# State-space decay rows fetched by DRAM-copy transfers, their mask added by VectorE, and the output matmuls of two heads issued side by side

## The diff under test

The rows of cumulative sums no longer go through PE. POOL writes the sums of all heads once to DRAM (`cs_dram`), and for each group fetches them back with four transfers that read the same rows for all 128 partitions, into `cs_rows` (four heads in each half q: 4 x 256 and 4 x 128 columns). The transfers for the next group are issued within the turn, as soon as ACT has read the fourth and the eighth head's rows. DVE adds the mask (`tri`, now float32) in place for four heads at once, at steps 15 and 25, on the blocks that need it. ACT's exponentials read `cs_rows` from SBUF instead of the PSUM bank. PE drops `sums_of_head`; the outputs of two heads are now four matmuls in a row at steps 26, 30, 34 and 38 (`y_of_heads`), into the two partition halves of a bank, with two banks and two pairs of weight buffers (`mt`, `mt_b`) in turns. The selector, the bf16 constants, the splitting of the sums and the 16 gathering transfers go away.

```diff
+            cs_dram = nc.dram_tensor("cs_dram", (HEADS, T), F32, kind="Internal").ap()
+            pool.wait_ge(dt_step, 17)
+            pool.dma_start(cs_dram, cs[:]).then_inc(cs_kept, 16)
+            pool.wait_ge(cs_kept, 16)
+            def spread_rows(i, q):
+                src = cs_dram[bass.ds(i * HPG + 4 * q, 4), :].partition_broadcast(P)
+                pool.dma_start(cs_rows[:, 4 * q:4 * q + 4, 0:T], src).then_inc(rows_in[q], 16)
+                pool.dma_start(cs_rows[:, 4 * q:4 * q + 4, T:3 * P], src[:, :, P:T]).then_inc(rows_in[q], 16)
...
             with pool.Fori(1, GROUPS) as i:
                 pool.wait_ge(misc_ready, i * MISC_S + (MISC_Q - MISC_S + 7))
                 stage_attention(i)
-                pool.wait_ge(y_mm, i * HPG)
+                for q in range(2):
+                    pool.wait_ge(dec_done, i * HPG + (4 * q + 4 - HPG))
+                    spread_rows(i, q)
                 stage_ssd(i)
...
             def decays(i, r):
-                act.wait_ge(sums_ready, i * HPG + (r + 1))
+                if r == 0:
+                    act.wait_ge(staged_ssd, i + 1)
+                if r % 4 == 0:
+                    act.wait_ge(rows_masked, i * 2 + (r // 4 + 1))
                 if r >= 2:
                     act.wait_ge(mt_done, i * HPG + (r - 1))
-                act.activation(dec[:, r % 2, 0:T], sums[:, 0:T], ACT.Exp, bias=ncs_st[:, 0, r:r + 1])
+                act.activation(dec[:, r % 2, 0:T], cs_rows[:, r, 0:T], ACT.Exp, bias=ncs_st[:, 0, r:r + 1])
...
+            def mask_rows(i, q):
+                dve.wait_ge(rows_in[q], i * 32 + 32)
+                blocks = cs_rows[:, 4 * q:4 * q + 4, :].rearrange("p r (n c) -> p r n c", n=3)[:, :, 0:3:2, :]
+                mask = tri[:].rearrange("p (r n c) -> p r n c", r=1, n=1).to_broadcast([P, 4, 2, P])
+                dve.tensor_tensor(blocks, blocks, mask, ALU.add).then_inc(rows_masked, 1)
...
+                    if j in (15, 25):
+                        mask_rows(i, j // 25)
...
-            def sums_of_head(i, r):
-                if r == 0:
-                    pe.wait_ge(staged_ssd, i + 1)
-                else:
-                    pe.wait_ge(dec_done, i * HPG + r)
-                mm(sums[:, 0:T], sel[:, r, :], cs_st[:])
-                mm(sums[:, T:3 * P], sel[:, r, :], cs_st[:, P:T], False)
-                mm(sums[:, 0:P], ident_b[:], tri_b[:], False)
-                mm(sums[:, T:3 * P], ident_b[:], tri_b[:], False).then_inc(sums_ready, 1)
-            def y_of_head(i, r):
...
+            def y_of_heads(i, q):
+                pe.wait_ge(mt_done, i * HPG + (2 * q + 2))
+                if q % 2 == 0:
+                    pe.wait_ge(misc_read, i * MISC_S + (MISC_Q + 8 + q // 2))
+                if q >= 2:
+                    pe.wait_ge(y_out, i * 4 + (q - 1))
+                weights = (mt, mt_b)[q % 2]
+                for s, c, at in ((0, 0, 0), (1, T, P)):
+                    for r in range(2):
+                        head = HEAD * (2 * q + r)
+                        last = mm(y_ps[q % 2][64 * r:64 * r + 64, at:T], xdt[:, s, head:head + HEAD],
+                                  weights[:, r, c:c + T - at], s == 0)
+                last.then_inc(y_mm, 1)
...
-                        if 21 <= j < 37 and j % 2 == 1:
-                            sums_of_head(i, (j - 21) // 2)
-                        if 24 <= j < 40 and j % 2 == 0:
-                            y_of_head(i, (j - 24) // 2)
+                        if j in (26, 30, 34, 38):
+                            y_of_heads(i, (j - 26) // 4)
```

More of the change, by code:

```diff
@@ L143, in build @@
         ones, at = place("ones", [P, P], F32, at)
-        ident_b, at = place("ident_b", [P, P], BF16, at)
-        tri_b, at = place("tri_b", [P, P], BF16, at)
+        tri, at = place("tri", [P, P], F32, at)
         eps, at = place("eps", [P, 8], F32, at)
+        mt_b, _ = place("mt_b", [P, 2, 3 * P], F32, at)
         sq, at = place("sq", [P, 2, T], F32, at)
@@ L185, in build @@
         v_tok, at = place("v_tok", [P, KVH, T], F32, at)
-        sel, at = place("sel", [16, HPG, P], F32R, at)
-        cs_g, at = place("cs_g", [16, GROUPS, T], F32R, at)
+        cs_rows, at = place("cs_rows", [P, HPG, 3 * P], F32, at)
         dw_tok, at = place("dw_tok", [P, 2, P], F32, at)
@@ L224, in build @@
         bank = [ctx.enter_context(nc.psum_tensor(f"bank{b}", [P, 512], F32)) for b in range(8)]
-        misc, sums, y_ps = bank[5], bank[6], bank[7]
+        misc, y_ps = bank[5], bank[6:8]
         raw_in = [sem(f"raw_in{s}") for s in range(4)]
@@ L232, in build @@
         x_in = [sem("x_in0"), sem("x_in1")]
-        par_in, small_in, skip_in, cs_in, x_again_in = (sem(n) for n in (
-            "par_in", "small_in", "skip_in", "cs_in", "x_again_in"))
+        par_in, small_in, skip_in, cs_kept, x_again_in = (sem(n) for n in (
+            "par_in", "small_in", "skip_in", "cs_kept", "x_again_in"))
+        rows_in, rows_masked = [sem("rows_in0"), sem("rows_in1")], sem("rows_masked")
         consts, skip_rows, par_mm, par_out, par_half = (sem(n) for n in (
@@ L242, in build @@
         tap_first, taps, tanhs, silus = sem("tap_first"), sem("taps"), sem("tanhs"), sem("silus")
-        sums_ready, dec_done, mt_done, y_mm, y_out = (sem(n) for n in (
-            "sums_ready", "dec_done", "mt_done", "y_mm", "y_out"))
+        dec_done, mt_done, y_mm, y_out = (sem(n) for n in ("dec_done", "mt_done", "y_mm", "y_out"))
         gated, sq_done, sq_added, rms_done, rstd_done = (sem(n) for n in (
@@ L361, in _ @@
             link, linked = links.link, links.linked
-            sel_f, _ = place("sel_f", [16, HPG, P], F32, RO)
             pool.memset(ident[:], 0.0)
             pool.memset(ones[:], 1.0)
-            pool.memset(tri_b[:], 0.0)
-            pool.memset(sel_f[:], 0.0)
+            pool.memset(tri[:], 0.0)
             pool.memset(eps[:, 0:1], EPS)
@@ L372, in _ @@
                                pattern=[[-1, P]], channel_multiplier=1)
[L373 to L389, removed]
+            pool.affine_select(out=tri[:], in_=tri[:], compare_op=ALU.is_ge, fill=NONE, base=0,
+                               pattern=[[1, P]], channel_multiplier=-1).then_inc(consts, 1)
+            cs_dram = nc.dram_tensor("cs_dram", (HEADS, T), F32, kind="Internal").ap()
[6 more added lines that the diff above has]
+                pool.dma_start(cs_rows[:, 4 * q:4 * q + 4, T:3 * P], src[:, :, P:T]).then_inc(rows_in[q], 16)
             def stage_attention(i):
@@ L401, in stage_ssd @@
                     pool.tensor_copy(dt_st[:, s, :], at(dw_tok))
-                    pool.tensor_copy(ncs_st[:, s, :], at(ncs_tok))
-                src = tile_of(cs_g, i)
-                pool.tensor_copy(cs_st[:], src.bitcast(F32)).then_inc(staged_ssd, 1)
+                    last = pool.tensor_copy(ncs_st[:, s, :], at(ncs_tok))
+                last.then_inc(staged_ssd, 1)
+            for q in range(2):
+                spread_rows(0, q)
             pool.wait_ge(tile_out, 20)
             stage_attention(0)
-            pool.wait_ge(cs_in, 16 * 16)
             stage_ssd(0)
@@ L576, in decays @@
             def decays(i, r):
-                act.wait_ge(sums_ready, i * HPG + (r + 1))
+                if r == 0:
+                    act.wait_ge(staged_ssd, i + 1)
+                if r % 4 == 0:
+                    act.wait_ge(rows_masked, i * 2 + (r // 4 + 1))
                 if r >= 2:
                     act.wait_ge(mt_done, i * HPG + (r - 1))
-                act.activation(dec[:, r % 2, 0:T], sums[:, 0:T], ACT.Exp, bias=ncs_st[:, 0, r:r + 1])
-                act.activation(dec[:, r % 2, T:3 * P], sums[:, T:3 * P], ACT.Exp,
+                act.activation(dec[:, r % 2, 0:T], cs_rows[:, r, 0:T], ACT.Exp, bias=ncs_st[:, 0, r:r + 1])
+                act.activation(dec[:, r % 2, T:3 * P], cs_rows[:, r, T:3 * P], ACT.Exp,
                                bias=ncs_st[:, 1, r:r + 1]).then_inc(dec_done, 1)
@@ L868, in _ @@
                             dt_chain(step)
-                    if p == 2 and j < 2:
-                        for step in ((17,), (18, 19))[j]:
-                            dt_chain(step)
+                    if p == 2 and j == 0:
+                        dt_chain(17)
                     if p == 2 and j == 4:
```

23 lines of the change are left out of this document (5 added, 18 removed).

## The program it belongs to

```python
a_cs  = cumsum(dt * a)                          # per head, 64 heads in 8 groups of 8
decay = exp(where(tri, cs[l] - cs[s], -inf))    # lower triangle: l >= s
cb    = einsum('lgn,sgn->gls', cm, bm)          # one per group
y     = einsum('gls,grls,sgrp->lgrp', cb, decay, x * dt)   # r: head of the group, p: 64 channels
y     = y + d_skip * x                          # then gated by SiLU(z)
```

## Where the time went without the edit

| what | value |
|---|---|
| time of the runs, median of 3 (lowest, highest) | 2010.13 us (2004.88, 2012.95) |
| span of the profiled execution, first to last instruction | 2003.8 us |
| PE busy | 1923.4 us, 96% of the span |
| DVE busy | 1334.9 us, 67% |
| ACT busy | 1138.2 us, 57% |
| POOL busy | 107.4 us, 5% |
| weight transfers (SP's queue), share of 16 DMA engines | 54.0% |
| share of PE in the chain that ended last | 88% |

### One profiled run, no edit

One profiled execution on the slowest core, in us unless ns is written; L12 is line 12 of the kernel. 1 busy time (PEld: TensorE's weight loads), 2 busy tenths in 40 slices (PEclk: granted clock), 3 DMA queues, 4 the chain that ended last, 5 costly groups with the idle time before them and its releaser, 6 DMA issues.

```text
span 2003.8 us, 38265 instructions
## 1 busy us (share of the span) xinstructions
PE 1923.4 (96%) x10808; PEld 1621.9 (81%) x10808; DVE 1334.9 (67%) x2581; ACT 1138.2 (57%) x2265; POOL 107.4 (5%) x182
## 2 busy tenths in 40 slices
PE   6999999999999999999999999999399999999997
PEld 5878878778778778788888888888288888888885
DVE  4656676676676676677766565655777777775555
ACT  5444555555555555577665555556366666665443
POOL 1100000000000000011100000011200000000000
PEclk9999999999999999999999999999599999999998
DMA  6546644444454454466665555565166666665652
GB/s 164 171 140 187 181 145 137 135 147 136 130 152 136 126 153 139 124 191 178 179 192 185 188 181 188 188 204 172 31 182 188 192 187 192 188 182 186 192 186 98
DMA packets 424267, 328.20 MB, mean 164 GB/s; under 512 B 28720, under 2 KB 422688, under 8 KB 423712
## 3 DMA queue, kind: packets, MB, share of 16 engines
q1 hardware_dynamic: 422368, 325.14, 54.0%
q0 software_dynamic: 800, 2.23, 0.3%
q10 hardware_dynamic: 1056, 0.32, 0.1%
HBM read 325.38 MB, written 2.10 MB: 163 GB/s over the span
## 4 chain that ended last, share of the span: by engine, by line
PE 88%; DVE 5%; ACT 3%; issue 2%; ACTq 1%; DVEq 0%; POOL 0%; POOLq 0%
PE bank L1291 54%; PE bank L1293 27%; PE bank L1298 6%; DVE cc L968 1%; ACT w_hi L474 1%; DVE w_lo L797 1%; ACT cc L563 1%; DVE mo L1175 0%; DVE x_t L1182 0%; PE bank L1404 0%; ACT tmp L481 0%; DVE yn L1076 0%; ACTq L460 0%; ACT h_t L504 0%; DVE o_s L957 0%
## 5 line engine op out<-in xcount | busy, mean ns | idle before, releaser
L797 DVE TENSOR_TENSOR w_lo<-raw,w_hi 128x512 fp32r<-128x512 f32 x1224 | 853.7, 705 | 542.2 <-ACT w_hi L474 530.5
L474 ACT ACTIVATE w_hi<-raw 128x512 fp32r<-128x512 f32 x1224 | 758.1, 629 | 526.5 <-PE bank L1293 523.3
L1291 PE MATMUL bank<-h_s,w_hi 128*128 128x512 f32 x2592 | 945.0, 406 | 6.1 <-DVE h_s L1124 4.0
L1293 PE MATMUL bank<-h_s,w_lo 128*128 128x256 f32 x2592 | 726.8, 280 | 0.0
L1291 PEld LDWEIGHTS bank<-h_s,w_hi 128*128 128x128 f32 x2592 | 488.0, 188 | 132.7 <-issue 19.3
L1293 PEld LDWEIGHTS bank<-h_s,w_lo 128*128 128x128 f32 x2592 | 490.6, 189 | 0.6
L1291 PE MATMUL bank<-o_s,w_hi 128*128 128x512 f32 x1280 | 450.7, 398 | 9.9 <-DVE w_lo L797 5.0
L1291 PE MATMUL bank<-y_s,w_hi 128*128 128x512 f32 x1024 | 362.3, 399 | 1.5 <-DVE w_lo L797 1.5
L1293 PE MATMUL bank<-o_s,w_lo 128*128 128x256 f32 x1280 | 357.7, 279 | 0.0
L1291 PEld LDWEIGHTS bank<-o_s,w_hi 128*128 128x128 f32 x1280 | 242.4, 189 | 68.2 <-issue 5.5
L1293 PE MATMUL bank<-y_s,w_lo 128*128 128x256 f32 x1024 | 287.5, 281 | 0.0
(11 more groups left out here) (188 smaller groups left out, 1061.2 us busy)
## 6 DMA issues: line engine op xcount, KB each, us to landing
raw<-in_w_in SPq DMA_DIRECT2D x576, 256.0 KB, 2.9
raw<-in_w_up SPq DMA_DIRECT2D x256, 256.0 KB, 3.2
raw<-in_w_ssm_out SPq DMA_DIRECT2D x128, 256.0 KB, 2.9
raw<-in_w_down SPq DMA_DIRECT2D x128, 256.0 KB, 3.0
raw<-in_w_attn_out SPq DMA_DIRECT2D x64, 256.0 KB, 3.0
raw<-in_w_mix_out SPq DMA_DIRECT2D x64, 256.0 KB, 3.1
x_rows<-in_x SPq DMA_DIRECT2D x2, 1024.0 KB, 6.3
raw<-in_w_in SPq DMA_DIRECT2D x4, 512.0 KB, 6.9
```

What stands on the lines that cost most here:

```text
L474: act.activation(w_hi[:, c % 4, :, :], raw[:, slot, 2 * m:2 * m + 2, :], ACT.Copy).then_inc(hi_done, 1)
L797: dve.tensor_tensor(w_lo[:, c % 4, :, :], raw[:, (c // 2) % 4, 2 * (c % 2):2 * (c % 2) + 2, :], w_hi[:, c % 4, :, :].bitcast(F32), ALU.sub ...
L1291: pe.matmul(bank[b][:], w_hi[:, w[0], w[1], w[2]], src[:, k0 + k, :], start=start and k == 0, stop=False, skip_group_check=True)
L1293: last = pe.matmul(bank[b][:, T:2 * T], w_lo[:, w[0], w[1], w[2]], src[:, k0 + k, 0:T], start=False, stop=True, skip_group_check=True)
```

## Expected

PE's own work was taken to bound the kernel: 104.8 us removed, less 38.7 for visits and 12.5 for waits, makes 53.6 us less. From the earlier runs' median that gives 1956.5, stated as 1957 us, range 1940 to 1980.

## On the chip

New time over old: 0.974, so faster.

| | before | after |
|---|---|---|
| median of the runs beside each other, us | 2008.26 | 1956.0 |
| lowest and highest of four runs, us | 2004.88, 2012.95 | 1949.1, 1960.62 |
| span of the profiled execution, us | 2003.8 | 1958.9 |

The ratio of the times is 0.974, with a 95% interval of 0.971 to 0.977: 52 us faster.

What follows compares the result with a forecast made beforehand.

Steps and rivals of the forecast that it cites:

- What PE loses: PE in stage S: 64 heads' sums at 0.64 us and outputs at 0.99 us go, together 104.8 us.
- What two heads cost: PE's 32 two-head output visits: partial overlap, 1.21 us each, 38.7 us added in all.
- rival (a): Output visits: both heads fully side by side, 7 us more gained, 1950 us; chance 0.26.
- The wait at step 26: PE waits 1.56 us before each turn's first visit, with the second mask in DVE's chain; 12.5 us over eight turns.
- the other three visits wait for nothing: Visits at steps 30, 34 and 38: nothing charged for waits, 4 us kept in the range.
- the prediction's own last sentence: Prediction wrong if PE waits for low parts in stage S, or visits at steps 30, 34 and 38 wait for DVE.
- (b): Output visits: no overlap of the two heads, 14 us less gained, 1971 us; chance 0.24.
- (c): Row transfers reading the same DRAM rows pile up and lengthen the turn, up to 2108 us at 0.41 us a piece; chance 0.06.
- (d): The wait at step 26 is absent: 12.5 us more gained, 1944 us; included in the forecast's 0.44.

Runs made afterwards that it cites:

- both edits: Changed kernel with its second mask addition moved from step 25 to step 21 and its four visits one half later; 1941.5 us.
- head by head: Changed kernel with each visit's matmuls ordered head 0, head 0, head 1, head 1, each head still in its own 64 partitions; 1953.5 us.
- both heads in one half: Changed kernel with head 1 of each visit summed into the same 64 partitions of the bank as head 0; 1973.4 us.
- rows once: Changed kernel without the row transfers of groups 1 to 7, the first group's rows serving all eight; 1954.5 us.
- mask early: Changed kernel with only the second mask addition of a turn moved from VectorE's step 25 to step 21; 1945.0 us.
- heads apart: Changed kernel with each head's two output matmuls alone again, after the even halves 24 to 38; 1975.0 us.
- visits later: Changed kernel with only the four visits of a turn moved one half later, after halves 27, 31, 35, 39; 1949.2 us.
- mask twice: Changed kernel with the second mask of a turn added twice; 1973.9 us.

## Review

### Why the prediction was right

The forecast was 1957 us, the median is 1956.0. That it comes within 1 us is luck: what the change removes and what the visits cost were both put too high, what PE waits was put too low, and these errors nearly cancel.

- **What PE loses** (41.2 us of sums, 63.6 us of outputs). The version with both edits has no wait for a product left, so its turn tests the sum without the waits: 75.60 - 66.92 = 8.7 us a turn, 69.4 us in all, where 104.8 - 31.8 = 73.0 were to be had with a visit at the price of one head. 0.45 us a turn is missing. Of that, 0.27 us is in the two waits for `o_s`, which make 1.36 us a turn there and made 1.09 in the kernel before (1.21 in the changed kernel). Where the rest lies stays open.
- **What two heads cost: this step failed.** The prediction laid out a visit as 1.21 us, because records started in program order in all rows of the kernel before; from this it had one head's records hold up the other's. In the changed kernel the visit costs what one head did, 0.80 us from its first record to the next half, and its rival (a) describes it rightly. The term of 38.7 us should have been 31.8. The order head by head shows that head 1's matmuls didn't wait for head 0's, which stood ahead of them in the program: four records had ended at 0.66 us, where in one half two had. The Trainium skill, page TensorEngine Tiling (Array Packing), section Key Properties, says that different tiles work in parallel. The records of 0.87 us agree. The Trainium skill, page TensorE: Matmul & The Clock Gate, section Packing small matmuls, has starts and ends of matmuls strictly in program order. The head-by-head records do not agree with that; the measurement decides.
- **The wait at step 26: right in place, cause and size.** 1.56 us were worked out, up to 1.70 measured; the mask, put at 1.17 us up to the next operation's start, took 1.13. The statement that the other three visits wait for nothing missed the third visit's 0.21 us; by the prediction's own last sentence a later visit that waits for DVE counts against it, though this wait is an eighth of the first one's. Together the waits are 15.1 us, 1.89 a turn against 1.56: 2.6 us more over eight turns.
- **What was not in it: the clock behind the wait.** Two turns of the profiled execution lost about 1.4 us each after the 1.70 us of idle PE. The prediction charged the wait alone and had no term for the clock.
- **Rivals.** (b) is excluded by the records and by the kernel with both heads in one half, which is what it described, at 1973 us. (c) is excluded by the landing times and by the kernel without 28 of the transfers. Its time at 0.041 us a piece is close, though the pieces are others: 3136 packets, 112 a transfer, took 1.8% of 16 engines' 1958.9 us, 0.18 us each, so 20 us of one engine's time for a transfer; 512 pieces at 0.041 us make 21. (d) is the experiment with both edits.
- **The sum.** 104.8 - 31.8 - 15.1 - 2.8 (clock) = 55.1 us, less the 3.6 missing above, is 51.5. PE's first matmul on `sq_sum`, in the stage behind S, starts at 803.29 us instead of 854.59: 51.3. With both edits it starts at 785.21, the 69.4 us named above. The median moved by 52.3. That matmul before, after and with both edits:

```profile
854.59 0.59 PE L1298 MATMUL bank<-sq_sum,ones 128*128 128x256 f32 x2
...
803.29 0.59 PE L1301 MATMUL bank<-sq_sum,ones 128*128 128x256 f32 x2
...
785.21 0.59 PE L1301 MATMUL bank<-sq_sum,ones 128*128 128x256 f32 x2
```

So the turn of 68.9 us was forecast at 68.9, with 0.9 too much for the visits against 0.33 too little for the waits and 0.45 too much for what is removed.

### What to carry to other kernels

When work leaves the busiest engine, that engine comes earlier to every later hand-over: walk the chain that feeds each of them, and look for an operation in it that nobody needs yet; moving one such mask by four steps gave 11 us, and giving the consumer one more half to do in front of the wait shortened the turn as much (67.7 us both). The small matmuls of two heads that fill different halves of the array's columns cost here as much as those of one, in both orders tried. A gap on PE can cost more than its length, since the clock may fall behind it.

### What the runs showed of the hardware

**The clock behind a short idle.** Behind a first visit that had waited 1.62 to 1.70 us, TensorE's clock fell to the 1.2 GHz level in 6 of 32 turns (four kernels: the changed one, both heads in one half, head by head, rows once); behind 2.96 us in 7 of 8; behind 0.56 us in none of 8, and no turn of the kernels with shorter waits is longer than its neighbours. What decides in which turn it falls stays open.

**Two paces at one granted clock.** Stage U isn't touched by the change, yet in the two profiled executions it took 6 us longer after it. PE in time in that stage, ten starts of pairs in each, first before, then after:

```profile
1599.85 0.39 PE L1291 MATMUL bank<-o_s,w_hi 128*128 128x512 f32 x1
...
1602.97 0.40 PE L1291 MATMUL bank<-o_s,w_hi 128*128 128x512 f32 x1
```
```profile
1549.79 0.40 PE L1294 MATMUL bank<-o_s,w_hi 128*128 128x512 f32 x1
...
1552.97 0.40 PE L1294 MATMUL bank<-o_s,w_hi 128*128 128x512 f32 x1
```

Nine pairs take 3.12 us before and 3.18 after, 0.347 and 0.353 us a pair, at a granted clock of 1.00 in both; the stage's 1024 pairs make 6 us or more. No kernel here changes the code of this stage, yet among ten profiled executions seven run it at 0.347 (before, mask early, both edits, heads in one half, head by head, heads apart, rows once) and three at 0.353 (after, visits later, mask twice), each pace held through the whole stage. This explains why the two profiled spans differ by only 44.9 us where stage S gave 51.3, and fits the profiled execution after being its slowest run; and visits later and mask early, with equal turns, are 8.6 us apart in their spans (1947.6 and 1939.0), most of it here. With one profile of each kernel it can't be said whether an execution or a program takes one pace, nor what sets it.
